# Moving the projection's pieces ahead of the older units' values and transposes within a slot

**Profiler page.** The page is one execution under the profiler, slowest core; times in us unless marked ns, Lnnn a source line. Parts: engine busy times, 40 slices in busy tenths (PEclk is TensorE's granted clock), DMA queues, the critical chain, the costliest instruction groups (busy, mean ns, idle before and its releaser), DMA issues. The chain is left out here.

```text
span 1413.7 us, 26343 instructions; the slowest of 8 cores (1395.2 to 1413.7 us)
## 1 busy us (share of the span) xinstructions
PE 1153.0 (82%) x7999; PEld 600.5 (42%) x7999; DVE 729.7 (52%) x1494; ACT 622.1 (44%) x1302; POOL 430.7 (30%) x618
## 2 busy tenths in 40 slices
PE   2498889999962675138999986299999999999996
PEld 0255656655531333113444443144444444444443
DVE  0275657888860874001344443056666666626555
ACT  0275545556661322012477778355555555521111
POOL 2253633443324232402355655412222121000000
PEclk9799999999995765569999998599999999999999
DMA  9742491100006799968021221535656343124331
GB/s 130 114 61 68 111 161 42 64 21 16 11 27 115 125 182 136 144 126 157 31 75 75 87 71 61 75 43 68 79 72 77 44 44 33 37 80 130 109 120 60
DMA packets 143353, 115.98 MB, mean 82 GB/s; under 512 B 62534, under 2 KB 127474, under 8 KB 143154
## 3 DMA queue, kind: packets, MB, share of 16 engines
q0 software_dynamic: 107120, 64.64, 34.0%
q1 hardware_dynamic: 36098, 49.67, 11.7%
HBM read 139.98 MB, written 30.27 MB: 120 GB/s over the span
## 5 line engine op out<-in xcount | busy, mean ns | idle before, releaser
L1676 PE MATMUL psum<-arena 128*128 128x512 bf16 (+1 forms) x1760 | 315.7, 343 | 0.0
L1676 PEld LDWEIGHTS psum<-arena 128*128 128x128 bf16 x1760 | 148.4, 98 | 167.2 <-issue 1.9
L619 PE MATMUL psum<-arena 128*128 128x512 bf16 (+3 forms) x952 | 199.9, 361 | 10.4 <-DMA arena<-wN 5.9
L1693 PE MATMUL psum<-arena 128*128 128x512 bf16 (+1 forms) x748 | 163.7, 382 | 4.3 <-DVE arena L1773 3.3
L787 ACT ACTIVATE arena<-psum,arena 128x256 bf16<-128x256 f32 (+1 forms) x320 | 115.6, 444 | 110.8 <-DVE arena L704 61.9
L575 POOL TENSOR_TENSOR arena<-arena 128x512 bf16<-128x512 f32 (+3 forms) x85 | 93.9, 1106 | 178.3 <-DVE arena L728 138.0
L1399 PE MATMUL psum<-arena 128*128 128x512 bf16 (+1 forms) x640 | 127.7, 357 | 16.3 <-PEq L920 7.7
L619 PEld LDWEIGHTS psum<-arena 128*128 128x128 bf16 (+1 forms) x952 | 102.7, 117 | 81.0 <-issue 20.6
L1785 DVE SCALAR_TENSOR_TENSOR arena<-arena 128x512 f32<-128x512 f32 x88 | 66.1, 752 | 133.4 <-ACT arena L1748 125.6
L1492 DVE TENSOR_TENSOR arena<-psum,arena 128x512 f32<-128x512 f32 (+1 forms) x80 | 44.6, 593 | 138.4 <-PE psum L1407 72.5
L1693 PEld LDWEIGHTS psum<-arena 128*128 128x128 bf16 (+1 forms) x748 | 73.9, 99 | 93.2 <-issue 7.3
(11 more groups left out here) (202 smaller groups left out, 1614.9 us busy)
## 6 DMA issues: line engine op xcount, KB each, us to landing
arena<-cb POOLq DMA_DIRECT2D x64, 256.0 KB, 17.2
arena<-wup POOLq DMA_DIRECT2D x44, 256.0 KB, 5.0
arena<-xp SPq DMA_DIRECT2D x16, 512.0 KB, 3.5
h_scr<-arena POOLq DMA_DIRECT2D x16, 512.0 KB, 2.9
arena<-h_scr SPq DMA_DIRECT2D x16, 512.0 KB, 4.3
y_p<-arena SPq DMA_DIRECT2D x16, 512.0 KB, 2.9
o_scr<-arena SPq DMA_DIRECT2D x48, 132.0 KB, 1.9
arena<-o_scr SPq DMA_DIRECT2D x16, 396.0 KB, 9.3
```

What stands on the lines that cost most here:

```text
L619: ins = pe.matmul(w_bank(key, nn, 0, 0, n), jb["x"](kc), jb["W"][:, kc, c0:c0 + nn], start=(kc == 0), stop=(kc == 7))
L1676: ins = pe.matmul(bank(2 * (c % 4) + part, TT_), wu[j % 3][:, kc, part * 128:(part + 1) * 128], hTv[:, kc, t0:t0 + TT_], start=(kc == 0), ...
L1693: ins = pe.matmul(bank(b0 + hf, 512, 0, 0, n), gT[:, j, s0:s0 + n], Wd[:, j, hf * 512:(hf + 1) * 512], start=(j == 0), stop=(j == NJ - 1))
```

**Timings so far.**

- time, median of 3 runs (lowest, highest): 1418.51 us (1415.15, 1507.99)
- time of the profiled execution: 1415.41 us
- its span, slowest core: 1413.7 us
- spans of the eight cores: 1395.2 to 1413.7 us
- busy: TensorE, VectorE, ScalarE, GpSimd: 1153.0, 729.7, 622.1, 430.7 us
- TensorE busy, 200 to 300 us of the span: 49.52 + 49.28 us
- TensorE busy, 300 to 400 us: 46.10 + 44.16 us
- VectorE busy, 200 to 300 us and 300 to 400 us: 78.61 and 81.20 us
- granted TensorE clock, 200 to 400 us: 1.00

**Computes.**

```python
qa, ka, va, qb, kb, vb, ga, gb = _project(x, w_in)
qa, ka, qb, kb = _rope(qa, pos), _rope(ka, pos), _rope(qb, pos), _rope(kb, pos)
s = _band_scores(qa..., ka, A_WINDOW)              # A: window 128, 8 query and 2 kv heads
p = _sink_softmax(s, _sink_logits(sink_a))
oa = _band_values(p, va).reshape(n, t, A_Q)
for g, (win, dil) in enumerate(((128, 1), (512, 4), (2048, 16))):   # B: 4 heads a group
    qg, kg, vg = (_stride_split(z[:, :, hs], dil) for z in (qb, kb, vb))
    s = _band_scores(qg[:, :, :, None], kg, win // dil)
    p, lse = _softmax_lse(s)
    outs.append(_stride_merge(_band_values(p, vg)[:, :, :, 0], n, dil))
    ...
```

**Change tried.** In each slot the pieces are put right behind the scores on TensorE, ahead of the values and of the probability transposes of older units; the order of PSUM uses follows. VectorE does the shift and the rotations ahead of emptying the outputs and the probabilities, and empties outputs before probabilities. ScalarE empties A outputs behind the exponentials and the value copies. The rings of V4 and V16 have one more buffer each.

```diff
-    V16 = A.alloc([5, 4, 65], BF16)
+    V16 = A.alloc([6, 4, 65], BF16)
...
-    V4 = A.alloc([10, 4, 65], BF16)
+    V4 = A.alloc([11, 4, 65], BF16)
...
     add_use(("X", 0, 0))
     for sl in slots:
+        for j, q in sl["pieces"]:
+            add_use(("M", j, q))
         if sl["old"][1] is not None:
             add_use(("O", sl["old"][1], 0))
         if sl["old"][0] is not None:
             add_use(("P", sl["old"][0], 0))
-        for j, q in sl["pieces"]:
-            add_use(("M", j, q))
         for e in sl["extras"]:
             add_use(e)
...
@@ tensor
                 if sl["unit"] is not None:
                     scores(sl["unit"])
+                for j, q in sl["pieces"]:
+                    piece(j, q)
                 if sl["old"][1] is not None:
                     values(sl["old"][1])
                 if sl["old"][0] is not None:
                     turn_p(sl["old"][0])
-                for j, q in sl["pieces"]:
-                    piece(j, q)
                 for kind, a, q in sl["extras"]:
...
@@ vector
-                if k1 is not None:
-                    empty_p(k1)
                 if k is not None:
                     shift(k)
-                if k2 is not None and units[k2][0] != "A":
-                    empty_o(k2)
                 for j, q in sl["pieces"]:
                     if (j, q) in rope_at:
                         rotate(j, q)
+                if k2 is not None and units[k2][0] != "A":
+                    empty_o(k2)
+                if k1 is not None:
+                    empty_p(k1)
...
@@ scalar
-                if sl["old"][1] is not None and units[sl["old"][1]][0] == "A":
-                    empty_o(sl["old"][1])
                 if sl["unit"] is not None:
                     exps(sl["unit"])
                 for j, q in sl["pieces"]:
                     if (j, q) in v_at:
                         copy_v(j, q)
+                if sl["old"][1] is not None and units[sl["old"][1]][0] == "A":
+                    empty_o(sl["old"][1])
```

More of the change, by code:

```diff
@@ L263, in job @@
                 r_, mb = i % 4, i // 4
-                jb.update(ti=16 + r_ * 4 + mb, T=QK4[i % 8], V=V4[:, i % 10, :, 0:64], xn=4 * mb + 3,
+                jb.update(ti=16 + r_ * 4 + mb, T=QK4[i % 8], V=V4[:, i % 11, :, 0:64], xn=4 * mb + 3,
                           x=lambda kc: xT[:, kc, mb * 512:(mb + 1) * 512].rearrange("p (m r) -> p r m", r=4)[:, r_, :])
@@ L267, in job @@
             else:
-                jb.update(ti=32 + i, T=QK16[i % 4], V=V16[:, i % 5, :, 0:64], xn=15,
+                jb.update(ti=32 + i, T=QK16[i % 4], V=V16[:, i % 6, :, 0:64], xn=15,
                           x=lambda kc: xT[:, kc, 0:SEQ].rearrange("p (m r) -> p r m", r=16)[:, i, :])
@@ L470, in val @@
         if kind == "G1":
-            return V4[:, (i - 4 * wh) % 10, 2 * c + jh, :]
-        return V16[:, i % 5, 2 * c + jh, :]
+            return V4[:, (i - 4 * wh) % 11, 2 * c + jh, :]
+        return V16[:, i % 6, 2 * c + jh, :]
     def width(k):
```

**Predicted.** TensorE was taken to set the pace in the projection and attention stage, with changed PSUM bank order adding waits. 1418.5 + 12 (dilated slots) + 9 (native jobs), rounded down for a shorter drain, gave 1438 us; range 1419 to 1455.

**Effect.** New time over old: 1.028, so slower.

The changed kernel takes 1456.3 us (median of 4 runs, 1453.3 to 1458.5) against 1416.8 us for the kernel before, run beside it: a ratio of 1.028 (95% interval 1.025 to 1.031), 39.5 us slower. The forecast was 1438 us, with a range of 1419 to 1455; it gave 0.70 to a result within 2% and 0.27 to one slower by over 2%. In some executions the cores of one die or of both ran longer at a lower clock; ratios and intervals leave these out, medians do not. Rows and stretches are of core 2 unless another is named.

The account below looks back on a forecast made before the run.

Parts of the forecast that it names:

- Dilated slots: Projection and attention stage: rope transposes wait for the rotation of their slot's first piece, about 0.4 us in some 30 slots, +12 us.
- 1.1 + 3.5 + 0.2 = 4.8 us: Dilated slot: 1.1 us from rope transposes to next pieces, 3.5 from pieces to rotation end, 0.2 for the signal; against 4.38.
- Native jobs: Nine jobs: 2 us lost at output transposes awaiting the value copy, 1 us won on exponential waits, in each; +9 us.
- The rest of the kernel only shifts: Everything outside the dilated slots and the nine native jobs: moves in time only, no term in the sum.
- 1409 us: Not slower: rotation and value copy come early enough that neither new bank wait binds; only 9 us of exponential waits vanish.
- 1450 us: Slower by over 2%: VectorE's lag adds to both new bank waits; chance of slower by over 2% 0.27.

**Why the prediction was right in direction and wrong in size.**

**The main cause, as measured.** The change made the kernel 39.5 us slower (1456.3 us against 1416.8) because, with a piece right behind the scores, the four PSUM banks that go round in order of use are wanted again before VectorE's rotation or ScalarE's value copy has emptied a piece. Moving two kinds of transposes to other banks, with no engine's order touched, took 13.7 us (rope transposes, dilated slots) and 14.1 us (transposes of the normalised output, native jobs) off the 1456.3 us. A second, smaller cause, 6.2 us: cache outputs went out later. The three edits together left 1426.0 us, 0.7% over the kernel before; with the old order put back in the native and sample jobs as well, the time was that of the kernel before (1415.3 us, ratio 1.0006).

**Dilated slots: mechanism and term held.** The forecast said that the rope transposes would take the bank of their own slot's first piece and wait for its rotation, in a loop of 1.1 + 3.5 + 0.2 = 4.8 us against 4.38, so 0.4 us in each of some 30 slots, 12 us. A slot with wide probabilities became 4.85 us long, as 1.19 + 3.51 + 0.15. On core 2, the 25 dilated slots away from the loads of the sample keys lost 12.8 us, which is 0.5 us a slot. That the rope transposes in another bank gave back 13.7 us does not make the term larger: a freed slot with narrow probabilities is shorter than in the kernel before (3.82 us against 4.0), and the four slots around the key loads also shrank, from 36.5 to 28.6 us.

**Native jobs: the step that failed.** The forecast set 2 us lost, where the transposes of the normalised output wait for the value copy of their slot's piece, against 1 us won, where probability transposes no longer wait for exponentials: 1 us net in each of nine jobs, 9 us. Measured on core 2, the nine jobs lost 20.7 us: a job went from 11.9 to 14.2 us. The win came, 7.2 us of waits in the nine jobs, and so did the loss at those transposes, 14.3 us; that alone would have been 7.1 us net. The forecast left out two things. A job's third piece has the bank of its second and stands until VectorE, which runs behind, has rotated that: 9.8 us in nine jobs. And clock was lost: in two of the nine jobs the slot behind the wait of those transposes ran at a granted clock of 0.55 and took 4.95 us instead of 3.28, 3.3 us in both.

**"The rest of the kernel only shifts": the other step that failed.** The forecast put the rest at nothing. Four dilated slots around the loads of the sample keys lost 10.0 us on core 2 (5.3 to 10.9 on the eight cores). The native and sample jobs at the start lost 4.3 us, again in waits for banks (3.0 us once, at transposes of x, for a value copy). The forecast looked at the engines' orders and at banks, and not at what the DMA queue waits for. The store of an attention output waits for VectorE to empty it; that moved behind the rotation, and the cache outputs stand behind the store in the queue. ScalarE's wait for their staging buffers grew from 12.8 to 24.4 us while the key loads run. Issuing the outputs ahead of the store brought those four slots from 36.5 to 27.3 us, against 26.5 in the kernel before, and the kernel 6.2 us; the same edit on the kernel before gave nothing (ratio 1.0001). Behind the stage some 6 us came back: it ended 48.2 us later and the kernel 41.8.

**The two other outcomes that the forecast named.** 1409 us, with neither new bank wait binding, did not come: both bound, in 27 rope transposes and 9 transposes of the normalised output. With the first gone from the narrow slots, the second gone altogether and the cache outputs early, the kernel took 1426.0 us, since a piece then waits for another piece's bank. 1450 us, with VectorE's lag added to both waits, is the nearer one, but it came in the native jobs only: in the dilated slots the rotation ended 3.51 us after the pieces began, where 3.48 was taken.

What stays open: of the last 9 us, which came back with the old order in the native and sample jobs, the share of bank waits and that of the changed orders on VectorE and ScalarE were not taken apart; the changed orders cost at most these 9 us, if nothing offsets them. With the three edits the rows show 18.4 us of TensorE's waits for banks of pieces between 300 and 400 us, somewhat more than there were, as some records of matmuls behind them are missing. Why the other bank for the rope transposes alone also shortened the stretch of the key loads is not shown.

**What to carry to other kernels.**

When a program gives out buffers in turn, in order of use, moving a use also moves who follows it in the buffer. Before such a move list for each use the one that comes n places later, and compare its new start with the time at which the slowest reader lets go. Then follow what each delayed emptying releases, DMA queues too: a store that waits holds up everything issued behind it.

**What the runs showed of the hardware.**

A wait of TensorE can cost more than its idle row: 0.18 us of idle went with a slot that was 0.47 us longer. In the kernel before an instruction started up to 0.16 us before the modelled end of the one ahead of it (0.45 us behind the start of transposes whose row says 0.61); that overlap is lost at a wait, and 0.12 us more lay behind the transposes that had waited.

A wait can also cost clock. In the changed kernel TensorE stood from 186 to 191.9 us for a value copy; the granted clock in that stretch was 0.50 (1.2 GHz), stayed there for 3.0 us of work behind it, and was back at 1.00 (2.4 GHz) from 197 us on (windows: stretch, length, busy time of PE, PEld, DVE, ACT, POOL, granted clock, DMA share, GB/s):

```profile
186.00:191.90 5.90, 0.00 (x0) 0.03 (x1) 0.86 (x2) 0.79 (x3) 1.42 (x2) 0.50 1.27 224
191.90:194.90 3.00, 3.00 (x8) 1.20 (x9) 0.00 (x0) 1.38 (x5) 0.00 (x0) 0.50 1.25 142
194.90:197.00 2.10, 2.10 (x18) 1.64 (x16) 1.24 (x3) 0.04 (x1) 0.00 (x0) 0.68 1.09 125
197.00:204.00 7.00, 4.93 (x47) 3.36 (x44) 4.38 (x11) 2.34 (x7) 3.21 (x3) 1.00 1.27 175
```

The 16 matmuls of that slot's pieces took 4.91 us against 2.79 in a slot at full clock, so a wait of 6.0 us cost about 8. The kernel before lost clock here too: TensorE was busy 0.61 of the 3.5 us from 184, and the granted clock was 0.74 from 187.5 to 190 us and 0.50 from 190 to 192. Not every wait did it: in the native jobs from 350 to 410 us of the changed kernel, with waits of up to 1.7 us in each, the granted clock was 1.00.
